# Rounding the last five token tiles of the state stage on GpSimd, and one causal convolution in two pieces

## The chip, the cores and the metric

The kernel runs on the 8 cores of one Trainium2 chip. Each core works on its own tokens; nothing is exchanged between cores. The metric is the device time of the slowest core in microseconds. Before the change it is 306.15 us (median of 3 executions, 304.45 to 306.94). The profile is of one further execution of 306.05 us, and shows core 3, the slowest, whose span from first to last instruction is 304.3 us. What lies around the span is 306.05 - 304.3 = 1.75 us.

## The reference

One step of a decoder layer: a combined projection feeds two token mixers, a gated linear attention (GLA) with 4 heads and a gated linear recurrence (RG-LRU) behind a causal convolution of width 4; then an output projection, two layer norms and a SwiGLU feed-forward part.

```python
proj = u @ w_in
q, k, v, g_gla, z_lr, x_rg, g_rg = split(proj)
log_a = log_sigmoid(z_lr @ gla_w_gate + gla_b_gate) / 16
o, s_new = gla_chunked(q, k, v, log_a, s_gla)         # S_t = diag(a_t) S_{t-1} + k_t^T v_t
o = o * rsqrt(mean(square(o)) + eps) * gla_norm_g
xc = sum_j x_rg[t - 3 + j] * rg_conv_w[j] + rg_conv_b    # causal convolution, width 4
r = sigmoid(xc @ w_a + b_a); i = sigmoid(xc @ w_x + b_x) # 8 diagonal blocks of 64
log_r = -8 * softplus(-lam) * r
h_t = exp(log_r) * h_{t-1} + sqrt(1 - exp(2 * log_r)) * (i * xc)
y = concat([o * silu(g_gla), h * gelu(g_rg)]) @ w_out
x = layer_norm(alpha * x + y)
x = layer_norm(alpha * x + (silu(x @ w_gate) * (x @ w_up)) @ w_down)
```

There are 1024 prompt tokens and 8 samples of 8 tokens; the model width is 1024, the recurrence is 512 wide, the feed-forward part 2816.

## The kernel before

Each core owns 128 prompt tokens and one sample of 8, 136 columns in all. The output of its tokens depends on all tokens ahead of them, so each core first works through 896 preceding tokens, its own 128 and the sample (1032 columns) for the two things that depend on the past: the recurrence (512 channels in four blocks of 128, called c = 0 to 3) and the keys and gates of the attention. Then it forms the attention's state from the 896 preceding tokens, and from there on computes only its 136 columns.

The engines run instruction streams that are written out by hand, one per engine, and meet at semaphores. An engine runs its stream strictly in order, so a wait holds everything behind it.

**Split products.** Where precision matters, a float32 operand is taken apart into a high part (rounded to float32r by a copy) and a low part (the rest, by a subtraction), and a product is three matmuls: high x high, low x high, high x low. Of a weight or token tile of 128 x 1024, ScalarE makes the high part (`tile_highs`, L878 to L881, tile `hi`, semaphore `tile_high`) and VectorE the low part (`tile_lows`, L1182 to L1186, tile `lo`, semaphore `tile_low`). `raw` is the tile as it was loaded; `lo` is written over it. Tiles 0 to 5 are weights of the projection (`wt`), tiles 6 to 12 are the 896 preceding tokens in 7 tiles of 128 (`xn`). Tiles 0 to 7 and 12 go through a ring of three buffers, tiles 8 to 11 into room that the projection frees as its last units end; SyncE issues these loads in order (L360).

**Order around the change.** TensorE runs the last projection units (L531 to L533), turns the decayed keys `kd` tile by tile (`turn_kd`, L613), and then the state stage: `state_products(t)` for t = 0 to 6 with tile 6 + t (L629 to L631, 8 products of 3 matmuls each), with the turns of keys 4 and 5 behind t = 0, that of key 6 behind t = 2, and the gate products of block c = 3 (L600) in two parts behind t = 4 and t = 5. `state_products(t)` waits for `kdt_low` (keys split by ScalarE in `kdt_highs`, L947, and VectorE in `kdt_lows`, L1267) and for `tile_low`. The turn of key 6 waits for `kdt_lows(4)`. The first gate part waits for all seven `kdt_lows` and for `half_copies(3)` (ScalarE, L943), which follows the convolution of block 3.

`rg_conv(c)` (VectorE, L1188 to L1201) is the convolution of a block: one `tensor_scalar` (L1196) and three `scalar_tensor_tensor` (L1199) over 1036 columns, each waiting for the one ahead of it. It waits until `proj_read` counts all three units of its block. In VectorE's stream `rg_conv(3)` stands between `tile_lows(8)` and `kdt_lows(4)`. `rg_scan(1)`, `tile_lows(12)`, `rg_decay(2)` and `rg_decay(3)` follow behind `kdt_lows(6)`.

Behind the state stage TensorE takes the state's weights (L679), the projections of the own columns (L690), the attention (L699 to L738), the output projection (L806), the layer norm's sums (L764), and the feed-forward part (L814, L820, L857); its weights stream through 8 slots of 1 MB each (L376), each refilled once its blocks have been used.

GpSimd issues the two half swaps of blocks 1 and 2 as DMAs (L458, L459), then waits for the last gate products and clears `sc` (L465); nothing else is in its stream until the layer norm (L472 to L481).

Of the kernel before, what the change touches and what calls it, by code (L numbers as in the profile page):

```python
# [38 lines left out]
NCH = 3  # L39
CN = T // NCH  # L40
# [11 lines left out]
XW = XR_W - HIST  # L52
# [24 lines left out]
KEY_TILES, XR_TILES = [3, 4], [0, 1, 2, 5]  # L77
N_WT = len(KEY_TILES + XR_TILES)
N_TILES = N_WT + NT
RING = 3  # L80
RING_TILES = [*range(N_WT + 2), N_TILES - 1]
# [27 lines left out]
UNITS = [(t, k) for t in range(N_WT) for k in range(NCH)]  # L109
# [30 lines left out]
def build(nc, xt, xz_in, xn, xo, zw_in, wt, stream, par_in, gw_in, wgate_in, mask_in, state_in,  # L140
          y_out, st_out_d, sp_out, ss_out):
    with ExitStack() as ctx:
# [30 lines left out]
        def sem(name):  # L173
            return ctx.enter_context(nc.semaphore(name))
# [18 lines left out]
        raw = [at(f"raw{b}", [P, KC, P], a) for b, a in enumerate(tile_at)]  # L193
        lo = [at(f"lo{b}", [P, KC, P], a, F32R) for b, a in enumerate(tile_at)]
        hi = [at(f"hi{b}", [P, KC, P], a + 4096, F32R) for b, a in enumerate(tile_at)]
# [4 lines left out]
        xr = new("xr", [P, 4, XR_W])  # L200
        R_RG = region(8 * size([P, XW]))
        rg = Pack(R_RG, 8 * size([P, XW]))
        xc = [rg(f"xc{b}", [P, XW]) for b in range(2)]
# [51 lines left out]
        par = new("par", [P, PA_N])  # L255
# [7 lines left out]
        def pa(a, n):  # L263
            return par[:, a:a + n]

        cw = pa(PA_CW, 16).rearrange("p (j c) -> p j c", j=4)
# [11 lines left out]
        tile_loaded = [sem(f"tile_loaded{b}") for b in range(len(tile_at))]  # L278
# [2 lines left out]
        ones_made, ident_made, consts_made = sem("ones_made"), sem("ident_made"), sem("consts_made")  # L281
        xz_loaded = [sem(f"xz_loaded{c}") for c in range(KC)]
        x_high, x_low, tile_high, tile_low = (sem(n) for n in ("x_high", "x_low", "tile_high", "tile_low"))
        half_swapped, swapped = sem("half_swapped"), [sem(f"swapped{c}") for c in range(1, 3)]
        z_done, z_read = sem("z_done"), sem("z_read")
        proj_done, proj_read, lowrank_done, lowrank_read = (
            sem(n) for n in ("proj_done", "proj_read", "lowrank_done", "lowrank_read"))
# [4 lines left out]
        conv_ready, gates_done, gates_read, decay_ready, room_ready, root_ready, xc_used, rg_done = (  # L292
            sem(n) for n in ("conv_ready", "gates_done", "gates_read", "decay_ready", "room_ready",
                             "root_ready", "xc_used", "rg_done"))
# [38 lines left out]
        def tile_slot(n):  # L333
            return RING_TILES.index(n) % RING if n in RING_TILES else RING + COLUMN_TILES.index(n)
# [92 lines left out]
        @block.gpsimd  # L427
        def _(pool):
            step = Steps(pool, pool_step)
            pool.memset(ones_dv[:, :], 1.0 / DV).then_inc(ones_made, 1)  # L430

            step(pool.memset(m01[:, :], 1.0))
            pool.memset(m01[:, PRE:PRE + OWN:CHUNK], 0.0)
            pool.memset(m01[:, PRE + OWN:PRE + OWN + 1], 0.0)
            pool.memset(m01[:, 0:1], 0.0)
            pool.wait_ge(par_loaded, 16)
            pool.memset(xr[:, :, 0:HIST], 0.0)
            pool.memset(xr[:, :, XR_N:XR_W], 0.0)
            pool.tensor_copy(xr[:, :, HIST + SEQ:HIST + SEQ + HIST],
                             pa(PA_HIST, 12).rearrange("p (c w) -> p c w", c=4))  # L440
            pool.memset(eps[:, :], RMS_EPS)
            pool.memset(ln_eps[:, :], LN_EPS)
            pool.memset(ones_d[:, :], 1.0 / D).then_inc(consts_made, 1)
            step(pool.memset(ident[:, :], 1.0))
            pool.affine_select(out=ident[:, :], in_=ident[:, :], compare_op=ALU.is_equal, fill=0.0, base=0,
                               pattern=[[-1, P]], channel_multiplier=1).then_inc(ident_made, 1)
            step(pool.memset(causal[:, :], 1.0))
            pool.affine_select(out=causal[:, :], in_=causal[:, :], compare_op=ALU.is_ge, fill=0.0, base=0,
                               pattern=[[1, P]], channel_multiplier=-1).then_inc(ident_made, 1)

            def swap_halves(c):


                pool.wait_ge(conv_ready, c + 1)
                if c == 2:
                    pool.wait_ge(half_swapped, 2)
                    pool.wait_ge(gates_done, NCH)
                pool.dma_start(xs[c % 2][0:64, :], xc[c % 2][64:128, :]).then_inc(swapped[c - 1], 16)  # L458
                pool.dma_start(xs[c % 2][64:128, :], xc[c % 2][0:64, :]).then_inc(swapped[c - 1], 16)  # L459

            for c in range(1, 3):
                swap_halves(c)

            pool.wait_ge(gates_done, 4 * NCH)
            pool.memset(sc[:, :, :], 0.0).then_inc(sc_cleared, 1)  # L465


            for i in range(2):
                n = len(LN_CEN) * i

                pool.wait_ge(r_ready, LN_M * i + 2)
                step(pool.tensor_tensor(part_sum[:, :], res[:, 0, :], res[:, 1, :], ALU.add))  # L472
                pool.wait_ge(r_ready, LN_M * i + 3)
                pool.tensor_tensor(part_sum[:, :], part_sum[:, :], res[:, 2, :], ALU.add).then_inc(mean_part, 1)

                pool.wait_ge(sqr_ready, n + 3)
                step(pool.tensor_tensor(sqr[:, 0:2, :], sqr[:, 0:2, :], sqr[:, 2:4, :], ALU.add))
                step(pool.tensor_tensor(sqr[:, 0, :], sqr[:, 0, :], sqr[:, 1, :], ALU.add))
                step(pool.tensor_tensor(sqr[:, 0, :], sqr[:, 0, :], sqr[:, 4, :], ALU.add))
                pool.wait_ge(sqr_ready, n + 4)  # L480
                pool.tensor_tensor(sqr[:, 0, :], sqr[:, 0, :], sqr[:, 5, :], ALU.add).then_inc(var_part, 1)  # L481
# [387 lines left out]
        def _(act):  # L869
            step = Steps(act, act_step)  # L870
# [6 lines left out]
            def tile_highs(n):  # L877
                b = tile_slot(n)  # L878
                act.wait_ge(tile_loaded[b], 16 * (RING_TILES.index(n) // RING + 1) if n in RING_TILES else 16)
                act.activation(hi[b][:, :, :], raw[b][:, :, :], ACT.Copy).then_inc(tile_high, 1)  # L880
# [115 lines left out]
            for p in range(2):  # L996
                ins = act.activation(soft[:, p, 0:PRE], cum[:, p, 0:PRE], ACT.Exp, scale=-1 / 16, bias=be[:, p:p + 1])
# [21 lines left out]
            read(17)  # L1019
            kdt_highs(2)  # L1020
            kdt_highs(3)
            tile_highs(8)
            kdt_highs(4)
            kdt_highs(5)
            tile_highs(9)
            tile_highs(10)
            half_copies(3)
            tile_highs(11)
            kdt_highs(6)
            tile_highs(12)  # L1030
            rg_tanh(3, 0)
            rg_tanh(3, 1)
            rg_tanh(3, 2)
# [48 lines left out]
            for j in range(2):  # L1082
                ins = act.activation(rs[:, 2 * j:2 * j + 2, :], ps[4 + j][:, 0:2 * W].rearrange("p (h w) -> p h w", h=2),
                                     ACT.Ln, bias=eps[:, 0:1])
# [38 lines left out]
        def _(dve):  # L1123
            step = Steps(dve, dve_step)
# [56 lines left out]

            def tile_lows(n):  # L1182
                b = tile_slot(n)
                dve.wait_ge(tile_high, n + 1)
                dve.tensor_tensor(lo[b][:, :, :], raw[b][:, :, :], hi[b][:, :, :].bitcast(F32), ALU.subtract  # L1185
                                  ).then_inc(tile_low, 1)  # L1186

            tile_lows(2)  # L1188

            def rg_conv(c):  # L1190

                if c >= 2:
                    dve.wait_ge(xc_used, c - 1)
                dve.wait_ge(proj_read, UNITS.index((XR_TILES[c], NCH - 1)) + 1)
                x = xc[c % 2]
                step(dve.tensor_scalar(x[:, :], xr[:, c, 0:XW], cw[:, 0, c:c + 1], par[:, PA_CB + c:PA_CB + c + 1],  # L1196
                                       ALU.mult, ALU.add))
                for j in range(1, 4):
                    ins = dve.scalar_tensor_tensor(out=x[:, :], in0=xr[:, c, j:j + XW], scalar=cw[:, j, c:c + 1], in1=x[:, :],  # L1199
                                                   op0=ALU.mult, op1=ALU.add)  # L1200
                    if j < 3:  # L1201
                        step(ins)
                ins.then_inc(conv_ready, 1)

            def rg_decay(c):

# [46 lines left out]
            for p in range(2):  # L1253
                ins = dve.tensor_tensor_scan(cum[:, p, :], m01[:, :], cum[:, p, :], 0.0, ALU.mult, ALU.add)
# [10 lines left out]
            def kdt_lows(t):  # L1265
                dve.wait_ge(kdt_high, t + 1)
                dve.tensor_tensor(kdt_l[:, t, :], ps[KD_BANKS[t]][:, 0:2 * P], kdt_h[:, t, :].bitcast(F32), ALU.subtract  # L1267
                                  ).then_inc(kdt_low, 1)
# [12 lines left out]
            kdt_lows(0)  # L1281
            kdt_lows(1)
            tile_lows(7)
            kdt_lows(2)
            kdt_lows(3)
            tile_lows(8)
            rg_conv(3)
            kdt_lows(4)
            kdt_lows(5)
            tile_lows(9)  # L1290
            tile_lows(10)
            tile_lows(11)
            kdt_lows(6)
# [264 lines left out]
```

## Time and profile before

| | |
|---|---|
| median of 3 executions | 306.15 us |
| profiled execution | 306.05 us |
| its span on the slowest core (3) | 304.3 us |
| TensorE busy | 292.2 us, 96% of the span |
| VectorE busy | 140.9 us, 46% |
| ScalarE busy | 119.6 us, 39% |
| GpSimd busy | 12.4 us, 4% |
| DMA | 65.46 MB, mean 215 GB/s |
| costliest line, L814 (gate and up products) | 672 matmuls, 78.0 us |
| state products, L629 to L631 | 168 matmuls |

The share of a busy engine is a mean over stages. The chain that ended last, which the profile follows back from the last instruction, is TensorE's in 84% of the span; VectorE and ScalarE hold 5% each. Busy times of TensorE overlap from one matmul to the next, since matmuls are pipelined, so its rate is read from the starts of matmuls. A name such as `L629` is a line of the kernel; `x3` behind a row says how many instructions it merges; what stands in brackets is the time that the engine stood idle ahead of it, and what ended that.

### The profile page before, as it was taken

How to read it: one execution, taken by the hardware profiler on the slowest of the kernel's cores; microseconds unless marked ns; L12 is line 12 of the kernel's file. 1: busy time of each engine (PE TensorE's matmuls, PEld its weight loads, DVE VectorE, ACT ScalarE, POOL GpSimd, SP SyncE). 2: the span in 40 equal slices, each digit the busy share in tenths (PEclk: the TensorE clock that was granted, in tenths of full speed). 3: DMA queues.
4: the chain of work that ended last, by engine and by line, in shares of the span. 5: the costliest groups of instructions: out<-in, count | busy, mean ns of one | idle time of the engine just before them, and what ended most of it. 6: DMA issues, size and time to landing. Idle time of an engine off the chain costs nothing.

```text
span 304.3 us, 5591 instructions; the slowest of 8 cores (301.2 to 304.3 us)
## 1 busy us (share of the span) xinstructions
PE 292.2 (96%) x2390; PEld 279.3 (92%) x2390; DVE 140.9 (46%) x274; ACT 119.6 (39%) x223; POOL 12.4 (4%) x36
## 2 busy tenths in 40 slices
PE   8899999999999799999999999999999999999990
PEld 7699987989899779999999999999999999999990
DVE  1578937699967993977523740000010000002115
ACT  3575557899696529341461350000000002000104
POOL 1020010010000000000001300000000000000200
PEclk9999999999999799999999999999999999999997
DMA  6999997050279969773467768888899888850002
GB/s 138 271 252 325 321 294 165 0 137 4 75 271 258 342 229 291 270 274 139 153 263 279 258 210 293 284 277 286 286 285 291 289 283 275 280 177 2 0 2 74
DMA packets 15753, 65.46 MB, mean 215 GB/s; under 512 B 2032, under 2 KB 7024, under 8 KB 10096
## 3 DMA queue, kind: packets, MB, share of 16 engines
q1 hardware_dynamic: 15408, 64.04, 65.6%
q0 software_dynamic: 320, 1.06, 1.5%
q8 instruction: 19, 0.31, 0.4%
q14 instruction: 6, 0.05, 0.1%
HBM read 63.19 MB, written 0.84 MB: 210 GB/s over the span
## 4 chain that ended last, share of the span: by engine, by line
PE 84%; DVE 5%; ACT 5%; DMA 3%; SPq 1%; issue 1%; ACTq 0%; DVEq 0%
PE ps L814 26%; PE ps L857 13%; PE ps L690 9%; PE ps L531 7%; PE ps L532 6%; PE ps L533 6%; PE ps L806 3%; DMA x_all<-xt 3%; PE ps L600 3%; PE ps L629 2%; PE ps L630 1%; PE ps L631 1%; PE ps L820 1%; DVE xc L1199 1%; PE ps L764 1%; PE ps L679 1%
## 5 line engine op out<-in xcount | busy, mean ns | idle before, releaser
L814 PE MATMUL ps<-x,slot 128*128 128x136 f32 x672 | 78.0, 279 | 0.0
L814 PEld LDWEIGHTS ps<-x,slot 128*128 128x128 f32 x672 | 77.9, 190 | 0.0
L531 PE MATMUL ps<-xr_all,hi 128*128 128x344 f32 x144 | 47.3, 329 | 1.6 <-DVE xr_all L1129 1.3
L532 PE MATMUL ps<-xr_all,hi 128*128 128x344 f32 x144 | 46.0, 319 | 0.0
L533 PE MATMUL ps<-xr_all,lo 128*128 128x344 f32 x144 | 45.9, 319 | 0.0
L857 PE MATMUL ps<-hid,slot 128*128 128x136 f32 x352 | 41.3, 279 | 0.0
L857 PEld LDWEIGHTS ps<-hid,slot 128*128 128x128 f32 x352 | 41.0, 190 | 0.0
L1461 DVE TENSOR_TENSOR hid<-sl,ps 128x136 f32<-128x136 f32 x21 | 6.2, 297 | 68.8 <-PE ps L814 68.2
L1118 ACT ACTIVATE sl<-ps 128x136 f32<-128x136 f32 x21 | 6.0, 284 | 67.6 <-PE ps L814 67.6
L531 PEld LDWEIGHTS ps<-xr_all,hi 128*128 128x128 f32 x144 | 27.0, 188 | 5.8 <-issue 4.0
L690 PE MATMUL ps<-x_own,slot 128*128 128x136 f32 x224 | 27.2, 280 | 0.0
L532 PEld LDWEIGHTS ps<-xr_all,hi 128*128 128x128 f32 x144 | 27.0, 188 | 0.0
L533 PEld LDWEIGHTS ps<-xr_all,lo 128*128 128x128 f32 x144 | 27.0, 188 | 0.0
L690 PEld LDWEIGHTS ps<-x_own,slot 128*128 128x128 f32 x224 | 26.4, 190 | 0.6 <-issue 0.5
L1096 ACT ACTIVATE sqr<-cen 128x136 f32<-128x136 f32 (+1 forms) x12 | 4.0, 353 | 53.2 <-DVE cen L1395 53.1
L629 PE MATMUL ps<-kdt_h,hi 128*128 128x256 f32 x56 | 16.9, 301 | 1.1 <-DVE lo L1185 1.1
L1185 DVE TENSOR_TENSOR lo<-raw,hi 128x1024 fp32r<-128x1024 f32 x11 | 13.3, 1221 | 9.5 <-ACT hi L880 9.5
L630 PE MATMUL ps<-kdt_l,hi 128*128 128x256 f32 x56 | 16.5, 296 | 0.0
L631 PE MATMUL ps<-kdt_h,lo 128*128 128x256 f32 x56 | 16.4, 292 | 0.0
L1199 DVE SCALAR_TENSOR_TENSOR xc<-xr,par,xc 128x1036 f32<-128x1036 f32 x12 | 15.6, 1298 | 0.4
L806 PE MATMUL ps<-y,slot 128*128 128x136 f32 x128 | 15.2, 279 | 0.0
L806 PEld LDWEIGHTS ps<-y,slot 128*128 128x128 f32 x128 | 15.0, 190 | 0.0
(232 smaller groups left out, 366.2 us busy)
## 6 DMA issues: line engine op xcount, KB each, us to landing
slot<-stream SPq DMA_DIRECT2D x44, 1024.0 KB, 5.5
x_all<-xt SPq DMA_DIRECT2D x24, 172.0 KB, 7.4
raw<-xn SPq DMA_DIRECT2D x7, 512.0 KB, 4.2
raw<-wt SPq DMA_DIRECT2D x4, 512.0 KB, 11.8
xs<-xc POOLq DMA_DIRECT2D x4, 259.0 KB, 5.7
t<-xz_in SPq DMA_DIRECT2D x2, 516.0 KB, 10.5
soft<-xz_in SPq DMA_DIRECT2D x2, 516.0 KB, 12.2
cum<-xz_in SPq DMA_DIRECT2D x2, 516.0 KB, 14.9
```

The lines of the kernel that those rows point to most:

```text
L531: pe.matmul(out, hi[b][:, c, :], xh[k][:, c, :], start=(c == 0), stop=False)
L532: pe.matmul(out, hi[b][:, c, :], xl[k][:, c, :], start=False, stop=False)
L533: return pe.matmul(out, lo[b][:, c, :], xh[k][:, c, :], start=False, stop=(c == KC - 1))
L629: pe.matmul(out, hi[b][:, d, :], kdt_h[:, t, :], start=(t == 0 and q == 0), stop=False)
L630: pe.matmul(out, hi[b][:, d, :], kdt_l[:, t, :], start=False, stop=False)
L631: ins = pe.matmul(out, lo[b][:, d, :], kdt_h[:, t, :], start=False, stop=(t == NT - 1 and q == 1))
L690: ins = pe.matmul(ps[n % 3][:, 0:W], weight(n * KC + c), x_own[:, c, :], start=(c == 0), stop=(c == KC - 1))
L806: ins = pe.matmul(ps[WO_BANKS[d % 3]][:, 0:W], weight(B_WO + b), y[:, c, :], start=first, stop=last)
L814: return pe.matmul(ps[2 * m + f % 2][:, 0:W], weight(B_GU + (2 * f + m) * KC + c), x1[:, c, :], start=(c == 0), stop=(c == KC - 1))
L857: ins = pe.matmul(ps[4 + d % 2][:, 0:W], weight(B_DN + b), hid[:, f, :], start=(f == 0), stop=(f == NF - 1))
L1185: dve.tensor_tensor(lo[b][:, :, :], raw[b][:, :, :], hi[b][:, :, :].bitcast(F32), ALU.subtract).then_inc(tile_low, 1)
L1199: ins = dve.scalar_tensor_tensor(out=x[:, :], in0=xr[:, c, j:j + XW], scalar=cw[:, j, c:c + 1], in1=x[:, :], op0=ALU.mult, op1=ALU.add)
```

## The change

The high parts of tiles 8 to 12 leave ScalarE's stream and go to GpSimd, behind its two half swaps, as one copy of 128 x 1024 each, with a semaphore `late_high` of their own that `tile_lows` waits for from tile 8 on. `rg_conv` can take a piece of the columns: for block 3 the first 688 columns (all that the units 0 and 1 give) are taken ahead of `kdt_lows(2)`, and the other 348 behind `tile_lows(9)`.

```diff
@@ -281,6 +281,7 @@
         ones_made, ident_made, consts_made = sem("ones_made"), sem("ident_made"), sem("consts_made")
         xz_loaded = [sem(f"xz_loaded{c}") for c in range(KC)]
         x_high, x_low, tile_high, tile_low = (sem(n) for n in ("x_high", "x_low", "tile_high", "tile_low"))
+        late_high = sem("late_high")
         half_swapped, swapped = sem("half_swapped"), [sem(f"swapped{c}") for c in range(1, 3)]
         z_done, z_read = sem("z_done"), sem("z_read")
         proj_done, proj_read, lowrank_done, lowrank_read = (
@@ -460,6 +461,11 @@
 
             for c in range(1, 3):
                 swap_halves(c)
+
+            for n in range(RING_TILES[-2] + 1, N_TILES):
+                b = tile_slot(n)
+                pool.wait_ge(tile_loaded[b], 16 * (RING_TILES.index(n) // RING + 1) if n in RING_TILES else 16)
+                pool.tensor_copy(hi[b][:, :, :], raw[b][:, :, :]).then_inc(late_high, 1)
 
             pool.wait_ge(gates_done, 4 * NCH)
             pool.memset(sc[:, :, :], 0.0).then_inc(sc_cleared, 1)
@@ -1019,15 +1025,10 @@
             read(17)
             kdt_highs(2)
             kdt_highs(3)
-            tile_highs(8)
             kdt_highs(4)
             kdt_highs(5)
-            tile_highs(9)
-            tile_highs(10)
             half_copies(3)
-            tile_highs(11)
             kdt_highs(6)
-            tile_highs(12)
             rg_tanh(3, 0)
             rg_tanh(3, 1)
             rg_tanh(3, 2)
@@ -1181,26 +1182,31 @@
 
             def tile_lows(n):
                 b = tile_slot(n)
-                dve.wait_ge(tile_high, n + 1)
+                if n <= RING_TILES[-2]:
+                    dve.wait_ge(tile_high, n + 1)
+                else:
+                    dve.wait_ge(late_high, n - RING_TILES[-2])
                 dve.tensor_tensor(lo[b][:, :, :], raw[b][:, :, :], hi[b][:, :, :].bitcast(F32), ALU.subtract
                                   ).then_inc(tile_low, 1)
 
             tile_lows(2)
 
-            def rg_conv(c):
+            def rg_conv(c, chunks=NCH, c0=0):
 
                 if c >= 2:
                     dve.wait_ge(xc_used, c - 1)
-                dve.wait_ge(proj_read, UNITS.index((XR_TILES[c], NCH - 1)) + 1)
-                x = xc[c % 2]
-                step(dve.tensor_scalar(x[:, :], xr[:, c, 0:XW], cw[:, 0, c:c + 1], par[:, PA_CB + c:PA_CB + c + 1],
+                dve.wait_ge(proj_read, UNITS.index((XR_TILES[c], chunks - 1)) + 1)
+                c1 = XW if chunks == NCH else chunks * CN
+                x = xc[c % 2][:, c0:c1]
+                step(dve.tensor_scalar(x, xr[:, c, c0:c1], cw[:, 0, c:c + 1], par[:, PA_CB + c:PA_CB + c + 1],
                                        ALU.mult, ALU.add))
                 for j in range(1, 4):
-                    ins = dve.scalar_tensor_tensor(out=x[:, :], in0=xr[:, c, j:j + XW], scalar=cw[:, j, c:c + 1], in1=x[:, :],
+                    ins = dve.scalar_tensor_tensor(out=x, in0=xr[:, c, j + c0:j + c1], scalar=cw[:, j, c:c + 1], in1=x,
                                                    op0=ALU.mult, op1=ALU.add)
                     if j < 3:
                         step(ins)
-                ins.then_inc(conv_ready, 1)
+                if chunks == NCH:
+                    ins.then_inc(conv_ready, 1)
 
             def rg_decay(c):
 
@@ -1281,13 +1287,14 @@
             kdt_lows(0)
             kdt_lows(1)
             tile_lows(7)
+            rg_conv(3, 2)
             kdt_lows(2)
             kdt_lows(3)
             tile_lows(8)
-            rg_conv(3)
             kdt_lows(4)
             kdt_lows(5)
             tile_lows(9)
+            rg_conv(3, NCH, 2 * CN)
             tile_lows(10)
             tile_lows(11)
             kdt_lows(6)
```

In VectorE's stream, at the state stage before the change, with `xc_91` the output of the convolution, `kdt_l` the low parts of the turned keys, and `lo_68` to `lo_73` the low parts of tiles 7 (`lo_68`), 8 (`lo_70`), 9 (`lo_71`), 10 (`lo_72`) and 11 (`lo_73`):

```order
L1185 TENSOR_TENSOR lo_68<-raw_61,hi_75 128x1024
L1267 TENSOR_TENSOR kdt_l<-ps,kdt_h 128x256 x2
L1185 TENSOR_TENSOR lo_70<-raw_63,hi_77 128x1024
L1196 TENSOR_SCALAR xc_91<-xr,par 128x1036
L1199 SCALAR_TENSOR_TENSOR xc_91<-xr,par,xc_91 128x1036 x3
L1267 TENSOR_TENSOR kdt_l<-ps,kdt_h 128x256 x2
L1185 TENSOR_TENSOR lo_71<-raw_64,hi_78 128x1024
L1185 TENSOR_TENSOR lo_72<-raw_65,hi_79 128x1024
```

and the same place of VectorE's stream after it:

```order
L1189 TENSOR_TENSOR lo_68<-raw_61,hi_75 128x1024
L1201 TENSOR_SCALAR xc_91<-xr,par 128x688
L1204 SCALAR_TENSOR_TENSOR xc_91<-xr,par,xc_91 128x688 x3
L1273 TENSOR_TENSOR kdt_l<-ps,kdt_h 128x256 x2
L1189 TENSOR_TENSOR lo_70<-raw_63,hi_77 128x1024
L1273 TENSOR_TENSOR kdt_l<-ps,kdt_h 128x256 x2
L1189 TENSOR_TENSOR lo_71<-raw_64,hi_78 128x1024
L1201 TENSOR_SCALAR xc_91<-xr,par 128x348
L1204 SCALAR_TENSOR_TENSOR xc_91<-xr,par,xc_91 128x348 x3
L1189 TENSOR_TENSOR lo_72<-raw_65,hi_79 128x1024
```

The convolution's larger piece moved ahead of `kdt_lows(2)` and `kdt_lows(3)`, and its smaller one behind the low part of tile 9; between the low parts of tiles 8 and 9 there are only two short subtractions left.

In ScalarE's stream at the same stage before, with `hi_77` to `hi_80` and `hi_76` the high parts of tiles 8 to 12:

```order
L947 ACTIVATE kdt_h<-ps 128x256 x2
L880 ACTIVATE hi_77<-raw_63 128x1024
L947 ACTIVATE kdt_h<-ps 128x256 x2
L880 ACTIVATE hi_78<-raw_64 128x1024
L880 ACTIVATE hi_79<-raw_65 128x1024
L943 ACTIVATE xs_104<-xc_91 64x1036 x2
L880 ACTIVATE hi_80<-raw_66 128x1024
L947 ACTIVATE kdt_h<-ps 128x256
L880 ACTIVATE hi_76<-raw_62 128x1024
```

and what GpSimd has in its stream there afterwards, between its last half swap and the clearing of `sc`:

```order
L459 DMA xs_103<-xc_90 64x1036
L460 DMA xs_103<-xc_90 64x1036
L468 CAST hi_77<-raw_63 128x1024
L468 CAST hi_78<-raw_64 128x1024
L468 CAST hi_79<-raw_65 128x1024
L468 CAST hi_80<-raw_66 128x1024
L468 CAST hi_76<-raw_62 128x1024
L471 MEMSET sc 128x512
```

The five copies are on GpSimd, in the order of the tiles; on ScalarE the four `kdt_highs` stand next to each other, then the two half copies and the last `kdt_highs`.

## Rows read from the trace of the kernel before

**Rows 1.** Spans and mean granted TensorE clock of two of the eight cores.
```profile
core 0: 303.8 us, clock 0.986
core 3: 304.3 us, clock 0.987
```

**Rows 2.** Timeline of TensorE, core 3: start, duration, instruction, idle before.
```profile
93.21 0.60 PE L613 MATMUL ps<-ident,kd 128*128 128x128 f32 x4
93.56 0.36 PE L629 MATMUL ps<-kdt_h,hi 128*128 128x256 f32 x1
...
99.19 0.28 PE L631 MATMUL ps<-kdt_h,lo 128*128 128x256 f32 x1
99.95 0.44 PE L613 MATMUL ps<-ident,kd 128*128 128x128 f32 x2 [0.47 <-DVE kdt_l L1267]
101.50 0.35 PE L629 MATMUL ps<-kdt_h,hi 128*128 128x256 f32 x1 [1.12 <-DVE lo L1185]
```

**Rows 3.** Chain that ended last, core 3, ahead of 101.50: start, duration, link.
```profile
94.74 0.82 DVE xc L1196
...
100.22 1.14 DVE lo L1185
```

**Rows 4.** Timeline of VectorE, core 3, 87 to 101 us.
```profile
87.89 1.23 DVE L1185 TENSOR_TENSOR lo<-raw,hi 128x1024 fp32r<-128x1024 f32 x1 [0.26 <-ACT hi L880]
92.39 0.76 DVE L1267 TENSOR_TENSOR kdt_l<-ps,kdt_h 128x256 fp32r<-128x256 f32 x2 [3.27 <-ACT kdt_h L947]
...
95.59 3.97 DVE L1199 SCALAR_TENSOR_TENSOR xc<-xr,par,xc 128x1036 f32<-128x1036 f32 x3
99.47 0.75 DVE L1267 TENSOR_TENSOR kdt_l<-ps,kdt_h 128x256 fp32r<-128x256 f32 x2
```

**Rows 5.** Chain of core 3: the first gate products of block 3.
```profile
108.93 1.33 PE ps L600 x16
```

**Rows 6.** Chain of core 2: tile 9 begins, and the same gate products.
```profile
99.98 0.36 PE ps L629
...
105.83 1.33 PE ps L600 x16
```

**Rows 7.** Stretches of cores 3 and 0: PE busy, granted clock, DMA share, GB/s.
```profile
101.50:106.00 4.50, 4.50 (x25) 0.62 1.00 344
...
140.00:150.00 10.00, 10.00 (x75) 0.83 0.32 107
```

**Rows 8.** Loads of token tiles: SyncE's issues, and time from issue to landing.
```profile
82.14 0.80 SPq L360 DMA_DIRECT2D raw<-xn  x2
...
85.90 0.81 SPq L360 DMA_DIRECT2D raw<-xn  x2
...
90.13 0.33 SPq L360 DMA_DIRECT2D raw<-xn  x1
...
DMA to landing us min/median/max: 3.5/4.2/5.2
```

**Rows 9.** Timeline of GpSimd, core 3: a fill and two additions.
```profile
0.95 0.96 POOL L432 MEMSET m<- 128x1032 f32 x1
...
160.44 0.47 POOL L472 TENSOR_TENSOR part_sum<-res 128x136 f32<-128x136 f32 x1 [45.81 <-DVE res L1384]
...
167.79 0.81 POOL L477 TENSOR_TENSOR sqr<-sqr 128x272 f32<-128x272 f32 x1 [5.90 <-ACT sqr L1096]
```

**Rows 10.** Timelines of GpSimd and VectorE in the layer norms, core 3.
```profile
169.91 0.47 POOL L481 TENSOR_TENSOR sqr<-sqr 128x136 f32<-128x136 f32 x1
...
170.08 0.46 DVE L1401 TENSOR_TENSOR shift_sum<-shift_sum,cen 128x136 f32<-128x136 f32 x1
...
290.74 0.30 DVE L1401 TENSOR_TENSOR shift_sum<-shift_sum,cen 128x136 f32<-128x136 f32 x1
```

**Rows 11.** Timelines of ScalarE and VectorE behind the state products, core 3.
```profile
109.80 0.55 ACT L934 ACTIVATE t<-ps,pk 128x346 f32<-128x346 f32 x1 [5.75 <-PE ps L600]
...
120.13 1.24 DVE L1209 SCALAR_TENSOR_TENSOR tn<-t,tn 128x1036 f32<-128x1036 f32 x1 [4.83 <-ACT t L953]
```

## Prediction

> **What bounds the kernel now.** I read the spans of the cores first: core 3 is the slowest with 304.3 us, core 0 follows with 303.8 [rows 1]. The profiled execution took 306.05 us, so 1.75 us lie around the span; it stands 0.1 us under the median of 306.15, and I make the sum against it. The chain that ended last is TensorE's for 84%, so the question is where TensorE stands still. Its timeline shows one such place in the state stage: the last product of tile 8 starts at 99.19, the turn of key 6 only at 99.95 after 0.47 us idle, and tile 9 at 101.50 after 1.12 us more [rows 2]. What ends the two waits is VectorE: the last `kdt_lows` pair and the low part of tile 9, which ends at 101.36 [rows 3]. VectorE is late because the convolution of block 3 lies between the low parts of tiles 8 and 9: from 94.74 [rows 3] to 99.47 [rows 4], 4.73 us.
>
> How much the stall costs: products follow each other by 0.12 us (48 matmuls of core 2 from 99.98 to 105.83, [rows 6]), and four transposes hold TensorE for 0.35 us (93.21 to 93.56, [rows 2]), so two hold it for 0.18. Unstalled, tile 9 would begin at 99.19 + 0.12 + 0.18 = 99.5. It begins at 101.5: **2.0 us** are lost. The wait is the same dependency on every core, so each core has about this to gain.
>
> Two more pieces belong to the slow cores. From tile 9 to the gate products core 3 takes 108.93 - 101.50 = 7.43 us [rows 2, 5], core 2 only 5.85 [rows 6]. The stretch from 101.5 to 106 on core 3 has a granted clock of 0.62, a mixture of 2.4 and 1.2 GHz; it comes right behind the stall, and costs 1.58 us. Core 0 has none there, but one between 140 and 150 (0.83, [rows 7]), where nothing is changed.
>
> **The change part by part.**
>
> *The conv in two pieces.* One `scalar_tensor_tensor` takes 3.97 / 3 = 1.32 us for 1036 columns [rows 4], a two-input operation 0.30 us for 136 [rows 10]: 1.13 ns a column. So the first piece is 0.6 + 3 x 0.93 = 3.4 us, the second 0.45 + 3 x 0.54 = 2.1 us (the first term, the `tensor_scalar`, estimated down from its 0.82 us). Together 5.5 us against 4.73, 0.8 more of VectorE. The first piece starts behind the low part of tile 7, at 89.05, and its inputs are there: it needs two of block 3's three units. VectorE stood idle there for 3.27 us until 92.39, waiting for ScalarE's `kdt_highs` [rows 4]. So it ends at about 92.5, and 3.3 of its 3.4 us cost nothing. `kdt_lows(2)` and `(3)` then take until 93.2, the low part of tile 8 (1.15 us from start to start) until 94.4, `kdt_lows(4)` and `(5)` until 95.0, the low part of tile 9 until 96.2, the second piece until 98.4, tiles 10 and 11 until 100.7. TensorE wants tile 8 at 99.19 - 23 x 0.12 = 96.4, tile 9 at 99.5, tile 10 at 102.4: slack 2.0, 3.3 and 2.8 us. With free high parts the whole 2.0 us are won.
>
> *The high parts on GpSimd.* ScalarE loses five copies of about 1 us, and none of them lay on the path but through VectorE's order; I price this at nothing. What it buys is that `kdt_highs(4)` and `(5)` don't queue behind tile 8. On GpSimd the copies must not be late. Tiles 8 and 9 are issued at 82.14 and about 82.6, 10 and 11 at 85.90 and 86.4, 12 at 90.13, with 4.2 to 5.2 us to landing [rows 8]: they lie in SBUF at about 86.5, 87, 90.5, 91 and 95. One copy of 1024 columns isn't in the trace. From below: a fill of 1032 columns takes 0.96 us [rows 9]. From above: a two-input addition goes from 0.47 to 0.81 us over 136 more columns [rows 9], 2.5 ns each, so 2.7 us. A copy has one input and I put it next to the fill: **1.05 us**. By itself that is early enough everywhere.
>
> *The two engines at once.* In the first layer norm VectorE's L1401, with two inputs in SBUF, takes 0.46 us while GpSimd's L481 runs until 170.38, and 0.30 us in the second, where GpSimd is silent [rows 10]: it got going only when GpSimd was done. The low parts of tiles and the convolution have two SBUF inputs as well, so each copy of GpSimd pushes VectorE back by up to its length. With 1.05 us: tile 9's copy (87.6 to 88.6) holds up the low part of tile 7 by 0.7 us; the copies of tiles 10 and 11 each get between two steps of the first piece, 0.8 us each. That puts the low part of tile 8 at 95.4 to 96.6, against the 96.4 wanted. The copy of tile 12, landed at 95, may get ahead of it and cost another 0.9 us, or come behind it. I take 0.5 us of stall in front of tile 8, and none in front of tile 9 (98.5 to 99.4 against 99.5 + 0.5). The gain is 2.0 - 0.5 = **1.5 us**.
>
> The Trainium skill, SBUF — State Buffer, section "Who interferes with whom", says the same of the pair of ports: a VectorE instruction with two SBUF inputs and a GpSimd instruction that reads SBUF lock each other out for a whole instruction; the trace agrees with its 0.46 against 0.30 us. Its page GPSIMD Engine Reference, section 3.1, has 1.03 cycles of 1.2 GHz an element for short loop bodies, and about 1.8 as the best of others: an estimate from it is 0.9 us or 1.5 us for 1024 elements, and the sum would be 303.5 by the first and about 307 by the second.
>
> *Behind the state products* everything hangs on TensorE. ScalarE waited 5.75 us for the gate products and VectorE 4.83 us for ScalarE behind them [rows 11]; both come earlier with TensorE. Next late would be `rg_scan(1)`, which ScalarE's tanh of block 3 waits for, and the low part of tile 12 behind it: by the times above 108 to 110, wanted at 110.4. So nothing of the gain is given back.
>
> *The sum.* Core 3: 304.3 - 1.5 - 1.58 (no long stall, no low clock behind it) = 301.2. Core 0: 303.8 - 1.5 = 302.3, with its piece between 140 and 150 as it was. The slowest core sets the time: 302.3 + 1.75 = 304.05, **304.0 us**.
>
> **The rivals.**
>
> *All is covered.* If the copy is at the fill's price, tile 8 is ready before tile 12's copy can interfere: 2.0 us, 303.8 - 2.0 + 1.75 = 303.5; without a piece of low clock on any core 304.3 - 1.58 - 2.0 + 1.75 = 302.5. For it: each microsecond of copy counts four times, and 0.96 is close to my 1.05. Against it: a conversion does more than a fill.
>
> *The stall only moves.* With a copy of 1.25 to 1.45 us, tile 8's low part comes 1.4 to 2.3 us after TensorE wants it; what is won before tile 9 is lost before tile 8. 305.4 to 306.4. For it: four of five copies land in the busiest 8 us of VectorE.
>
> *Slower: GpSimd's copies starve VectorE.* The place is the first piece, whose every step lets a waiting copy in. With 1.6 us a copy, four are in front of tile 8's low part and it ends at about 99.5: 3.1 us of stall against 2.0, and the low clock behind it stays. 304.3 + 1.1 + 1.75 = 307.15; with 2.3 us a copy about 310. It decides from about 1.35 us a copy. For it: the additions' 2.5 ns a column. Against it: they read two inputs.
>
> **How the numbers follow.** The forecast 0.45 (303.6 to 305.2), all covered 0.2, the stall moves 0.17, slower 0.18. The range leaves out the far end of the second (under 302.5) and of the last (over 307.2), 0.17 together. A measurement of this kernel tells about 1% from no change, 3.1 us. Faster than that needs the full gain and no low clock elsewhere: 0.17. Slower by over 1% needs copies of 2 us: 0.07. The rest is 0.76.
>
> **What the profile after would show.** Right: no idle of VectorE between tile 7's low part and `kdt_lows(2)`; tile 9 begins 0.35 us after tile 8's last product; a stall of TensorE in front of tile 8, if any, under 1 us; GpSimd's casts at 1.0 to 1.2 us; some steps of the first piece near 1.8 us instead of 0.93; ScalarE's `kdt_highs(4)` right behind the turn. Wrong: casts over 1.35 us, steps of the convolution unstretched by GpSimd, a low clock in the state stage without a stall ahead of it, or a new wait of TensorE at the gate products (`rg_scan(1)` late) or at tile 12. A copy's length is the number that would make the prediction wrong.

## The result and the profile after

| | before | after |
|---|---|---|
| median | 306.13 us (20 executions) | 304.18 us (20 executions) |
| ratio | | 0.9932, 95% interval 0.9917 to 0.9947 |
| span of the slowest core, profiled | 304.3 us | 302.3 us |
| TensorE busy | 292.2 us, 96% | 292.0 us, 97% |
| GpSimd busy | 12.4 us | 19.8 us |

The change makes the kernel 0.7% faster, 304.18 us against 304.0 forecast. In some executions the cores of a die, or of both, ran at a lower granted clock throughout; ratios with an interval and mean spans leave those executions out, and a time that has such a clock is given with it and decides nothing.

The spans of the changed kernel, beside [rows 1]:

```profile
core 0: 301.0 us, clock 0.992
...
core 3: 302.3 us, clock 0.986
```

VectorE of core 3, beside [rows 4]. This core reaches tile 7 0.6 us earlier than in the profile before (92.95, where [rows 2] have 93.56), so 0.6 is to be added in a comparison:

```profile
87.27 1.23 DVE L1189 TENSOR_TENSOR lo<-raw,hi 128x1024 fp32r<-128x1024 f32 x1 [0.26 <-ACT hi L886]
88.42 1.36 DVE L1201 TENSOR_SCALAR xc<-xr,par 128x688 f32<-128x688 f32 x1
89.81 4.41 DVE L1204 SCALAR_TENSOR_TENSOR xc<-xr,par,xc 128x688 f32<-128x688 f32 x3
94.14 0.75 DVE L1273 TENSOR_TENSOR kdt_l<-ps,kdt_h 128x256 fp32r<-128x256 f32 x2
94.81 1.21 DVE L1189 TENSOR_TENSOR lo<-raw,hi 128x1024 fp32r<-128x1024 f32 x1
...
96.60 1.39 DVE L1189 TENSOR_TENSOR lo<-raw,hi 128x1024 fp32r<-128x1024 f32 x1
97.92 0.45 DVE L1201 TENSOR_SCALAR xc<-xr,par 128x348 f32<-128x348 f32 x1
98.41 1.81 DVE L1204 SCALAR_TENSOR_TENSOR xc<-xr,par,xc 128x348 f32<-128x348 f32 x3
```

The idle 3.27 us ahead of `kdt_lows(2)` are filled by the first piece. But it takes 5.7 us (88.42 to 94.14), not 3.4. Its steps one by one show why, beside GpSimd's copies:

```profile
89.81 1.81 DVE L1204 SCALAR_TENSOR_TENSOR xc<-xr,par,xc 128x688 f32<-128x688 f32 x1
91.66 1.59 DVE L1204 SCALAR_TENSOR_TENSOR xc<-xr,par,xc 128x688 f32<-128x688 f32 x1
93.29 0.94 DVE L1204 SCALAR_TENSOR_TENSOR xc<-xr,par,xc 128x688 f32<-128x688 f32 x1
```

```profile
86.12 1.13 POOL L468 CAST hi<-raw 128x1024 fp32r<-128x1024 f32 x1 [20.45 <-DMA raw<-xn]
87.39 2.01 POOL L468 CAST hi<-raw 128x1024 fp32r<-128x1024 f32 x1
89.86 1.04 POOL L468 CAST hi<-raw 128x1024 fp32r<-128x1024 f32 x1 [0.45 <-DMA raw<-xn]
91.19 1.34 POOL L468 CAST hi<-raw 128x1024 fp32r<-128x1024 f32 x1 [0.29 <-DMA raw<-xn]
95.30 1.62 POOL L468 CAST hi<-raw 128x1024 fp32r<-128x1024 f32 x1 [2.77 <-DMA raw<-xn]
```

A copy alone takes 1.04 us. A step that meets one takes 1.6 to 1.8, one that meets none 0.94. The one-input `tensor_scalar` is held too: 1.36 us here, where it takes 0.63 on the five cores on which no copy meets it, and the prediction had only two-input instructions held. It goes both ways: the copy of tile 9 is stretched to 2.01 us by the low part of tile 7 that it runs into, that of tile 12 to 1.62 by the low part of tile 8.

TensorE of core 3, the rows that answer to the two waits of [rows 2]:

```profile
95.75 0.28 PE L637 MATMUL ps<-kdt_h,lo 128*128 128x256 f32 x1
96.16 0.35 PE L635 MATMUL ps<-kdt_h,hi 128*128 128x256 f32 x1
...
98.95 0.28 PE L637 MATMUL ps<-kdt_h,lo 128*128 128x256 f32 x1
...
99.21 0.36 PE L635 MATMUL ps<-kdt_h,hi 128*128 128x256 f32 x1
```

Between tiles 8 and 9 nothing is lost any more: from the last product of the one to the first of the other 0.26 us (98.95 to 99.21) where it was 2.31 (99.19 to 101.50). In front of tile 8 there is a new short wait, 96.16 - 95.75 - 0.12 = 0.29 us, which ends with the low part of tile 8 at 96.02. Every core has one: counted like this, from start to start, it is 0.08 to 0.91 us. The profile prints idle time only from the modelled end of the matmul ahead, so on most cores its brackets are silent; on core 6, the longest wait, they show 0.75:

```profile
95.44 0.36 PE L635 MATMUL ps<-kdt_h,hi 128*128 128x256 f32 x1 [0.75 <-DVE lo L1189]
```

The low clock of [rows 7] is gone from 100 to 110 on every core, but core 3 now has one between 140 and 150, where core 0 had it before, and so have cores 1, 4, 6 and 7:

```profile
100.00:110.00 10.00, 10.00 (x92) 1.00 0.99 342
140.00:150.00 10.00, 10.00 (x71) 0.83 0.36 116
```

Its price stands in the chain of core 3: 32 matmuls of the own projections, right behind the small products of the attention, take 5.57 us there, which took 3.90 us in the chain of core 3 before, 1.67 us less. After the change, and before it:

```profile
143.05 5.57 PE ps L696 x32
```

```profile
146.86 3.90 PE ps L690 x32
```

**The stage by itself.** A span also holds what lies ahead of the stage, which differs by 2 us and more between cores and executions. The stage is measured from the first product of tile 7 to the first product with the state's weights, all in the starts of matmuls. On core 2 before the change these are 113.87 - 92.03 = 21.84 us, with the two pieces alone (an experiment below, core 1) 111.95 - 92.12 = 19.83:

```profile
92.03 0.36 PE L629 MATMUL ps<-kdt_h,hi 128*128 128x256 f32 x1
...
113.87 0.55 PE L679 MATMUL ps<-slot,mt 128*64 128x128 f32 x6
```

```profile
92.12 0.36 PE L629 MATMUL ps<-kdt_h,hi 128*128 128x256 f32 x1
...
111.95 0.33 PE L679 MATMUL ps<-slot,mt 128*64 128x128 f32 x2
```

The same for every kernel of this document:

| kernel | length of the stage | cores |
|---|---|---|
| before | 21.84 to 21.87 us | 6 |
| before, with a stretch of low clock in it | 23.40 | 2 |
| changed | 19.91 to 20.82, mean 20.22 | 16 |
| GpSimd's copies alone | 21.97 to 22.44 | 5 |
| the same, with a stretch of low clock in it | 23.50 to 23.71 | 3 |
| the two pieces alone | 19.83 | 24 |
| only tiles 8 and 9 on GpSimd | 19.83 | 14 |
| the same, with a clock of 0.81 to 0.89 from 108 us on | 20.16 and 20.23 | 2 |
| convolution whole, one place later | 21.77 to 21.79 | 8 |
| each copy twice | 22.29 to 22.62 | 8 |
| fills for copies | 19.83 | 8 |

### The profile page after: what moved, and what is told of

Read it like the earlier page. It is cut to its first block, busy times and chain, and to the rows that moved or that the text cites. A ratio compares the mean times of both kernels' runs of the same rounds, so it can differ in the third digit from the quotient of the medians.

```text
span 302.3 us, 5596 instructions; the slowest of 8 cores (299.5 to 302.3 us)
## 1 busy us (share of the span) xinstructions
PE 292.0 (97%) x2390; PEld 279.6 (93%) x2390; DVE 143.8 (48%) x278; ACT 114.9 (38%) x218; POOL 19.8 (7%) x41
## 4 chain that ended last, share of the span: by engine, by line
PE 92%; DVE 3%; DMA 2%; ACT 1%; issue 1%; SPq 1%; ACTq 0%; DVEq 0%
PE ps L820 26%; PE ps L863 13%; PE ps L696 9%; PE ps L537 8%; PE ps L538 7%; PE ps L539 7%; PE ps L812 3%; PE ps L606 3%; PE ps L635 2%; PE ps L636 2%; PE ps L637 2%; DMA x_all<-xt 2%; PE ps L826 1%; PE ps L770 1%; PE ps L685 1%; PE ps L530 1%
## 5 line engine op out<-in xcount | busy, mean ns | idle before, releaser
L696 PE MATMUL ps<-x_own,slot 128*128 128x136 f32 x224 | 28.9, 291 | 0.0
L696 PEld LDWEIGHTS ps<-x_own,slot 128*128 128x128 f32 x224 | 28.1, 200 | 0.6 <-issue 0.5
L1204 DVE SCALAR_TENSOR_TENSOR xc<-xr,par,xc 128x1036 f32<-128x1036 f32 (+2 forms) x15 | 17.8, 1184 | 0.5
L635 PE MATMUL ps<-kdt_h,hi 128*128 128x256 f32 x56 | 16.2, 289 | 0.1
L636 PE MATMUL ps<-kdt_l,hi 128*128 128x256 f32 x56 | 15.8, 282 | 0.0
L637 PE MATMUL ps<-kdt_h,lo 128*128 128x256 f32 x56 | 15.7, 280 | 0.0
```

The costliest lines, as they stand in the source:

```text
L635: pe.matmul(out, hi[b][:, d, :], kdt_h[:, t, :], start=(t == 0 and q == 0), stop=False)
L636: pe.matmul(out, hi[b][:, d, :], kdt_l[:, t, :], start=False, stop=False)
L637: ins = pe.matmul(out, lo[b][:, d, :], kdt_h[:, t, :], start=False, stop=(t == NT - 1 and q == 1))
L696: ins = pe.matmul(ps[n % 3][:, 0:W], weight(n * KC + c), x_own[:, c, :], start=(c == 0), stop=(c == KC - 1))
L1204: ins = dve.scalar_tensor_tensor(out=x, in0=xr[:, c, j + c0:j + c1], scalar=cw[:, j, c:c + 1], in1=x, op0=ALU.mult, op1=ALU.add)
```

## The experiments

Theory: the gain is the place of the convolution, and GpSimd's copies only take from it, by the lock. Rivals: the copies on GpSimd carry (part of) the gain; nothing is lost to the lock; any early end of the wait will do.

**One part alone: GpSimd's copies.** The convolution goes back, whole, to its old place.

```diff
-            rg_conv(3, 2)
             kdt_lows(2)
             kdt_lows(3)
             tile_lows(8)
+            rg_conv(3)
             kdt_lows(4)
             kdt_lows(5)
             tile_lows(9)
-            rg_conv(3, NCH, 2 * CN)
```

> The five copies on GpSimd, the convolution of block 3 whole and at its old place. Theory (the gain is the place of the convolution; GpSimd's copies only cost VectorE time): the convolution still lies between the low parts of tiles 8 and 9, and two copies of 1.04 us or so (tile 12's surely) hold up its steps, so tile 9 begins 2.5 to 3.5 us after tile 8's last product (2.3 before the change); ratio to before 1.000 to 1.005. Rival (ScalarE's copies were what kept VectorE late): the stall shrinks to under 1.3 us, ratio 0.993 to 0.996.

Measured: 325.31 us against 324.20 before, both at mean clocks of 0.92 to 0.95, so the trace has to decide; the two cores shown had the full clock in the state stage. The steps of the whole convolution are stretched from 3.97 [rows 4] to 4.79 us by tile 12's copy, and the two waits of [rows 2] are back, 0.57 to 1.05 and 1.1 us by core. Tile 9 begins 2.40 to 2.88 us after tile 8's last product (2.31 before; 2.5 to 3.5 were expected), later by the one step that a copy stretches. VectorE of core 7 and TensorE of core 4:

```profile
94.76 4.79 DVE L1204 SCALAR_TENSOR_TENSOR xc<-xr,par,xc 128x1036 f32<-128x1036 f32 x3
```

```profile
100.22 0.44 PE L619 MATMUL ps<-ident,kd 128*128 128x128 f32 x2 [0.89 <-DVE kdt_l L1273]
101.78 0.35 PE L635 MATMUL ps<-kdt_h,hi 128*128 128x256 f32 x1 [1.11 <-DVE lo L1189]
```

The rival falls: ScalarE's copies were not what kept VectorE late. Without the pieces the stage is no shorter than before (21.97 us and more).

**The other part alone: the two pieces.** ScalarE makes all high parts, in its old order; GpSimd's copies and their semaphore are gone as well, which the excerpt leaves out.

```diff
+            tile_highs(8)
             kdt_highs(4)
             kdt_highs(5)
+            tile_highs(9)
+            tile_highs(10)
             half_copies(3)
+            tile_highs(11)
             kdt_highs(6)
+            tile_highs(12)
```

> The convolution in two pieces as in the change, the high parts of tiles 8 to 12 on ScalarE as before. Theory (the gain is the place of the convolution): steps of the first piece 0.94 us each, unstretched; low part of tile 8 done at about 94.4 on the slow core's clock, 2 us ahead of TensorE; no stall in front of tile 8 or 9; ratio 0.992 to 0.995, at least as good as with GpSimd. Rival (both parts are needed): ScalarE's order makes the low part of tile 8 or 9 late again or the half copies late at the gate products, ratio 0.996 or more.

Measured: 320.53 us (before 324.20, changed 321.86, all at mean clocks of 0.92 to 0.95), and 303.75 us in one more execution, beside which the changed kernel had a ratio of 0.9941 (0.9832 to 1.0049). What decides between the two are more executions side by side:

> Two pieces, all high parts on ScalarE, a third time, for a comparison by undisturbed cores. Theory (the changed kernel loses 0 to 0.8 us a core in front of tile 8 to GpSimd's copies, this one nothing): ratio 0.990 to 0.993, at or up to 0.002 under the changed kernel of this call. Rival: no difference between the two, or the changed kernel ahead by 0.001 or more.

> The changed kernel, to compare with: 0.993 by both theories (0.991 to 0.995).

They gave 303.56 us, ratio 0.9908 (0.9877 to 0.9938), and the changed kernel beside it 304.70 us, 0.9952 (0.9931 to 0.9973). These intervals overlap. Over all cores of these executions the mean span is 302.65 us before (184 spans), 301.01 in the changed kernel (96) and 300.35 with the pieces alone (88), each with a standard error of 0.10 to 0.12, which separates them: the pieces alone give 2.3 us a core, the whole change 1.6. The stage says how much of that is its own: 2.02 us of gain with the pieces alone, 1.6 with the whole change. So **GpSimd's part costs 0.4 us in the stage**. It costs 0.7 us by spans; of that, about 0.2 us goes with stretches of low clock elsewhere, which 54% of the changed kernel's cores have and 40% of those with the pieces alone (an estimate, at 1.67 us each). Whether the copies have a part in those is not shown. In the trace of core 1 the first piece is unstretched, the low part of tile 8 ends at 93.38, and there is no wait in front of tile 8 or 9 on any core:

```profile
87.60 0.63 DVE L1197 TENSOR_SCALAR xc<-xr,par 128x688 f32<-128x688 f32 x1
88.26 2.88 DVE L1200 SCALAR_TENSOR_TENSOR xc<-xr,par,xc 128x688 f32<-128x688 f32 x3
91.06 0.75 DVE L1269 TENSOR_TENSOR kdt_l<-ps,kdt_h 128x256 fp32r<-128x256 f32 x2
92.16 1.22 DVE L1185 TENSOR_TENSOR lo<-raw,hi 128x1024 fp32r<-128x1024 f32 x1 [0.35 <-ACT hi L880]
```

What ScalarE's copy costs here is the 0.35 us in brackets, and nobody waits for it. This is the faster version of the two.

**Only tiles 8 and 9 on GpSimd.** ScalarE takes 10 to 12 while it would wait for the convolution; only the line on GpSimd is shown.

```diff
-            for n in range(RING_TILES[-2] + 1, N_TILES):
+            for n in (8, 9):
```

> The changed kernel with only tiles 8 and 9 on GpSimd; ScalarE, which waits 6.6 us for the convolution there, takes 10, 11 and 12 ahead of the half copies. Theory (what is left of the stall is GpSimd's copies of tiles 10 to 12 in the way of the first piece and of tile 8's low part): steps of the first piece at 0.94 us but for one that tile 9's copy may hold, no stall in front of tile 8 on any core, 0.0 to 0.8 us better on a core than the changed kernel, ratio 0.991 to 0.993. Rival (nothing left there): the ratio of the changed kernel, 0.993, and the same stalls.

321.15 us against 324.20 before and 321.86 changed, all at mean clocks of 0.92 to 0.95, and 303.55 and 304.72 us in two more executions, which decide nothing either (ratio 0.9884, 0.9749 to 1.002). The trace of core 5 shows the lock where it was expected: tile 9's copy stretches the low part of tile 7, and the steps of the piece are free of it.

```profile
87.77 2.02 DVE L1192 TENSOR_TENSOR lo<-raw,hi 128x1024 fp32r<-128x1024 f32 x1 [0.28 <-ACT hi L886]
...
90.38 2.88 DVE L1207 SCALAR_TENSOR_TENSOR xc<-xr,par,xc 128x688 f32<-128x688 f32 x3
```

TensorE waits nowhere in front of tiles 8 and 9 on any of 16 cores, and the stage has the same 19.83 us as with the pieces alone wherever the clock was full, so the loss of the changed kernel came from the copies of tiles 10 to 12. Whether this kernel or the pieces alone is faster as a whole stays open.

**The convolution whole, one place later.** The kernel before with one line moved.

```diff
             tile_lows(8)
-            rg_conv(3)
             kdt_lows(4)
             kdt_lows(5)
             tile_lows(9)
+            rg_conv(3)
```

> The kernel before with one line moved: the convolution whole, behind the low part of tile 9. Theory (it is enough that the convolution doesn't stand between tiles 8 and 9; the idle 3.3 us of VectorE needn't be used): the convolution ends about 101.3 on the slow core's clock, the low part of tile 10 at 102.5 against 102.4 wanted, the last kdt_lows at about 104.3 ahead of the gate products at 105.3, so a stall of 0 to 0.4 us in place of 2.0; ratio 0.992 to 0.996. Rival (the idle time of VectorE in front of tile 8 is needed for the first piece): the stall comes back in front of tile 10 or at the gate products by more than 1 us, ratio 0.997 or more.

304.75 us in one execution decides nothing, but the stage does: 21.77 to 21.79 us on all eight cores, 0.1 us less than before, so the gain of 2.0 us is spent and the expectation (0 to 0.4 us of stall) is missed. In front of tile 9 there is no wait left, in front of tile 10 0.27 us (0.39 from start to start against 0.12), as was expected there. Two others have come at the gate products of block 3, on core 0:

```profile
104.80 0.47 PE L600 MATMUL ps<-xc,gw 64*64 64x346 f32 x1 [0.67 <-DVE kdt_l L1267]
110.01 0.50 PE L600 MATMUL ps<-xc,gw 64*64 64x344 f32 x1 [0.79 <-ACT t L935]
```

The convolution ends at 99.8. ScalarE's half copies wait for it, tile 11's high part and the last `kdt_highs` stand behind them, and VectorE stands idle for that; then `rg_scan(1)` is late, and ScalarE's tanh and the second gate part with it:

```profile
99.81 2.16 ACT L943 ACTIVATE xs<-xc 64x1036 f32<-64x1036 f32 x2 [5.21 <-DVE xc L1199]
```

```profile
103.09 1.23 DVE L1185 TENSOR_TENSOR lo<-raw,hi 128x1024 fp32r<-128x1024 f32 x1 [2.18 <-ACT hi L880]
```

So filling VectorE's idle time with the first piece is needed: it brings the convolution's end, and with it the chain to the gate products, ahead in time. From the start of tile 7's low part to the convolution's end it is 99.78 - 86.32 = 13.46 us here and 97.40 - 86.45 = 10.95 with the pieces alone, where ScalarE has the same order. In the changed kernel it is 12.95 (87.27 to 100.22), since the copies stretch the convolution; there ScalarE has no high part of tile 11 between the half copies and the last `kdt_highs`, and no wait comes of it.

**Each copy twice.** The first waits for nothing but the tile, the second follows it.

```diff
-                pool.tensor_copy(hi[b][:, :, :], raw[b][:, :, :]).then_inc(late_high, 1)
+                step(pool.tensor_copy(hi[b][:, :, :], raw[b][:, :, :]))
+                pool.tensor_copy(hi[b][:, :, :], raw[b][:, :, :]).then_inc(late_high, 1)
```

> The changed kernel with each of GpSimd's five copies done twice, one behind the other. Theory (GpSimd and VectorE lock each other out, so VectorE is put back by each copy that it meets): 2.1 us a tile, the low part of tile 8 comes 3 to 5 us later than in the changed kernel, TensorE waits 3 to 5 us in front of tile 8, every step of the first piece takes 1.6 to 1.9 us; ratio 1.000 to 1.010. Rival (only the copies' own lateness counts, not the lock): tile 8's second copy ends at about 88.5 and tile 9's at about 91, all ahead of their use, steps stay at 0.94, stall in front of tile 8 under 0.8 us, ratio 0.992 to 0.996.

306.43 us, ratio 0.9997 (0.9973 to 1.0021): the whole gain is spent, and the stage is 0.4 to 0.8 us longer than before, so the rival falls. All 24 steps of the first pieces take 1.58 to 1.59 us. But the theory's stall is missed: TensorE waits 0.74 to 1.39 us in front of tile 8 by the brackets, not 3 to 5, and 0.60 to 1.26 in front of tile 10. TensorE and VectorE of core 0:

```profile
97.54 0.36 PE L636 MATMUL ps<-kdt_h,hi 128*128 128x256 f32 x1 [0.74 <-DVE lo L1190]
...
104.90 0.35 PE L636 MATMUL ps<-kdt_h,hi 128*128 128x256 f32 x1 [1.26 <-DVE lo L1190]
```

```profile
90.58 4.84 DVE L1205 SCALAR_TENSOR_TENSOR xc<-xr,par,xc 128x688 f32<-128x688 f32 x3
...
100.50 3.12 DVE L1205 SCALAR_TENSOR_TENSOR xc<-xr,par,xc 128x348 f32<-128x348 f32 x3
```

These rows fit two engines that take turns, each operation of VectorE held up by one copy at most (no step is stretched by more than one copy's 1.04 us). In the first piece there are four operations to be held, and two of the three steps were held already; what the second copies add is above all the second piece, whose steps take 3.12 instead of 1.81 us and whose `tensor_scalar` takes 1.17 instead of 0.45, and that is the wait in front of tile 10.

**Fills for copies.** GpSimd fills the high parts of tiles 8 to 12 with zero.

```diff
-                pool.tensor_copy(hi[b][:, :, :], raw[b][:, :, :]).then_inc(late_high, 1)
+                pool.memset(hi[b][:, :, :].bitcast(F32), 0.0).then_inc(late_high, 1)
```

> The changed kernel with GpSimd's five copies replaced by fills of the same size with zero (the high parts of tiles 8 to 12 are left out, their low parts hold the whole value; everything else runs as it did). It asks whether it is GpSimd's reading that holds up VectorE. Theory (the read side is what two-input VectorE instructions share with GpSimd): fills of about 0.95 us, steps of the first piece at 0.94 us and the low parts at 1.22 us next to them, no stall in front of tile 8; only the tensor_scalar may be stretched. Rival (any GpSimd instruction holds up VectorE): steps stretched to 1.6 to 1.8 us as with the copies.

One execution, 304.72 us, says nothing by itself. The trace of core 6 has fills of 0.95 to 0.96 us at 87.30, 90.55 and 91.81, and VectorE next to them at its own pace:

```profile
90.55 0.96 POOL L468 MEMSET hi<- 128x1024 f32 x1 [2.30 <-DMA raw<-xn]
```

```profile
88.04 1.22 DVE L1189 TENSOR_TENSOR lo<-raw,hi 128x1024 fp32r<-128x1024 f32 x1 [0.27 <-ACT hi L886]
...
89.85 2.88 DVE L1204 SCALAR_TENSOR_TENSOR xc<-xr,par,xc 128x688 f32<-128x688 f32 x3
```

On all eight cores the steps of the first piece take 0.93 to 0.94 us and the low parts 1.21 to 1.23, no core waits in front of tile 8, and the stage has 19.83 us. So it is GpSimd's reading that two-input instructions of VectorE wait for, not its work as such. The Trainium skill says so too (SBUF — State Buffer, "Who interferes with whom"): they contend with a GpSimd instruction that reads SBUF, "not with one that only writes it".

The one-input `tensor_scalar` is another case: on core 2 it took 0.71 us beside a fill, where it takes 0.45 to 0.46 alone, as the expectation left open.

```profile
96.08 0.95 POOL L468 MEMSET hi<- 128x1024 f32 x1 [2.21 <-DMA raw<-xn]
```

```profile
96.52 0.71 DVE L1201 TENSOR_SCALAR xc<-xr,par 128x348 f32<-128x348 f32 x1
```

## Why the prediction was right, and where it was not

*The stall and its price: right.* 2.0 us were said to be lost between tiles 8 and 9, on every core. 2.31 us from product to product have become 0.26, and with the pieces alone the stage is 2.02 us shorter on every core that had no low clock in it.

*The conv in two pieces: right.* Steps of 0.94 (0.93 said) and 0.60 us (0.54 said) where nothing holds them; the first piece lies in VectorE's idle time. That the convolution had to end there for the gate products as well was only touched on, as "next late"; the kernel with the whole convolution one place later shows that it is half of the point.

*The high parts on GpSimd: the price right, the sign right.* 1.04 us a copy against 1.05, put next to the fill. The lock was priced at 0.5 us of stall: measured waits in front of tile 8 of 0.02 to 0.91 us on the sixteen cores of two profiles of the changed kernel, 0.3 in the mean, and 0.4 us on the length of the stage. The stretched steps (1.81 and 1.59) and the late low part of tile 8 (96.02, 96.6 on the clock of before, said 95.4 to 96.6) came as worked out; that the one-input `tensor_scalar` is held as well (1.36 against 0.63) was not in the sum. What the prediction did not see is that this part buys nothing: without it the kernel is faster.

*The gain of 1.5 us on a core: right.* The stage gives 1.6 us, and so do the spans (302.65 to 301.01); on cores without a low stretch, those with a mean clock of 0.989 and more, it is 1.3 us (301.46 to 300.19).

*The low clock: the step that failed.* The sum took 1.58 us off core 3, with "no long stall, no low clock behind it", gave it 301.2 us, and left the stretch between 140 and 150 to core 0. Core 3 had one there itself and a span of 302.3. The prediction also left out core 1, at 303.9 us between the two, with a stretch like core 3's:

```profile
core 1: 303.9 us, clock 0.987
```

What did hold is that the stretch behind the stall goes: two of eight cores had it before and three of eight with GpSimd's copies alone, where the stall is back, but none of 16 in the two profiles of the changed kernel. The stall alone does not bring it, though: the other six cores had the same stall before and full clock behind it, and all eight cores with the copies done twice waited twice and had none.

That this stretch moved to the own projections is not shown. In the executions side by side, 58% of the cores had a mean clock under 0.989 before (107 of 184) and 54% after (52 of 96), which looks like a move. But 21 cores before were at 0.982 or lower, and none after. The one such core that was profiled, at 0.980 with the pieces alone, had two stretches, between 10 and 20 and between 140 and 150. A core with two was the slowest in 11 of the 23 executions before, if the others are like it. So a part of the 1.58 us did come as a gain, by fewer cores with two stretches: the time of the slowest core fell by 1.95 us (306.13 to 304.18), a core's mean span by 1.6.

The number came out partly by luck. 302.3 was said for core 0, and it is core 3's span, 1.1 us above what was worked out for that core. That some core of eight would have a stretch was to be expected, since about half of them have one, but the prediction took it from one core of one profile. What decides which core gets one is not settled.

*The rivals.* "All is covered" describes the kernel without GpSimd's copies, where TensorE waits nowhere: 303.56 us against the 303.5 given. "Slower" was priced by four copies that each hold VectorE for their whole length. Twice the work per tile cost 1.7 us and not the 3 to 5 that this gives, but in two copies, between which VectorE gets its turn; one copy of 2 us was not tried, so whether the range's upper end was too far out stays open.

*What was to be seen.* VectorE without idle time, tile 9 at 0.26 us behind tile 8 (0.35 said), a wait in front of tile 8 under 1 us, copies at 1.04, `kdt_highs(4)` right behind the turn (93.01): all there. `rg_scan(1)` did become what ScalarE waits for at the gate products, with 4.78 us idle ahead of its tanh at 107.61 ended by VectorE, and still no wait of TensorE came of it:

```profile
107.61 0.55 ACT L940 ACTIVATE t<-ps,pk 128x346 f32<-128x346 f32 x1 [4.78 <-DVE st_out L1243]
```

## What to carry to other kernels

When TensorE waits for VectorE, look first for a long operation that stands in VectorE's queue ahead of the late one and for idle time of VectorE ahead of that: reordering one, and cutting it where its first inputs are ready early, gave all of the gain here. Moving work to an idle GpSimd is not free where VectorE reads two SBUF operands at the same time; price it by how many of VectorE's operations a GpSimd read can hold up, each once. Before calling a stall's end a gain, follow the chain behind it, since the same operation may be wanted there too. And where spans scatter, measure the stage that was changed, from one instruction to another: here it told kernels apart that the times did not.

## What the runs showed of the hardware

A conversion of 128x1024 float32 to float32r takes GpSimd 1.04 us alone, next to a fill's 0.96, and up to 2.1 us against VectorE. A two-input instruction of VectorE that meets it takes up to 0.9 us more (a step 1.81 against 0.94, a low part 2.10 against 1.22), also with two copies in a row; beside fills it takes what it takes alone. The one-input `tensor_scalar` is held by both: 1.36 us against 0.63 beside a copy (688 columns), 0.71 against 0.46 beside a fill (348 columns, seen once). A stretch of low TensorE clock (half speed, 1.2 of 2.4 GHz, while TensorE stays busy) costs 1.5 to 1.7 us. Behind the stall it came on five of the 16 cores of the two kernels with the whole convolution between tiles 8 and 9, and on none of the changed kernel's; another, 40 us later and right behind the attention's small products, is there on nine of the 16 cores of the changed kernel.
